# Loads reordered at the start of a hybrid encoder layer, and three quarters of w_out cast into DRAM ahead of use

**Profile.** One profiled execution on the slowest core, in us unless ns is written; L12 is line 12 of the kernel. 1 busy time (PEld: TensorE's weight loads), 2 busy tenths in 40 slices (PEclk: granted clock), 3 DMA queues, 4 the chain that ended last, 5 costly groups with the idle time before them and its releaser, 6 DMA issues.

```text
span 2048.8 us, 37650 instructions; the slowest of 8 cores (2023.4 to 2048.8 us)
## 1 busy us (share of the span) xinstructions
PE 1860.5 (91%) x14704; PEld 1069.0 (52%) x14704; DVE 734.8 (36%) x1478; ACT 473.5 (23%) x752; POOL 242.1 (12%) x265
## 2 busy tenths in 40 slices
PE   2985999999999788699989999999999999999995
PEld 1763767766775444244445444454545454444542
DVE  3632344334433243135102332415151523324158
ACT  2642444444444444022100000000000000000004
POOL 1031111112112641100100000000000000000000
PEclk9998999999999899899999999999999999999998
DMA  8569376556646452950776264453453553635204
GB/s 193 191 127 127 52 83 73 61 73 70 71 64 67 43 74 76 229 68 1 120 107 82 42 83 68 57 83 56 69 83 42 83 70 54 83 56 68 42 1 185
DMA packets 264627, 167.74 MB, mean 82 GB/s; under 512 B 130769, under 2 KB 253361, under 8 KB 259576
## 3 DMA queue, kind: packets, MB, share of 16 engines
q0 software_dynamic: 237056, 114.07, 44.7%
q1 hardware_dynamic: 27400, 51.26, 7.6%
HBM read 257.89 MB, written 21.45 MB: 136 GB/s over the span
## 4 chain that ended last, share of the span: by engine, by line
PE 79%; DMA 7%; DVE 5%; issue 4%; ACT 3%; POOL 2%; DVEq 0%; ACTq 0%; POOLq 0%; SPq 0%
PE score L865 16%; PE score L868 16%; PE bank L884 16%; PE bank L613 6%; PE bank L626 3%; PE score L839 3%; PE bank L741 3%; PE bank L839 2%; DMA wv<-w_in 2%; PE bank L597 2%; DMA wgu<-w_up 2%; PE score L699 2%; POOL ut L1526 1%; PE bank L768 1%; DMA ktm<-ck 1%
## 5 line engine op out<-in xcount | busy, mean ns | idle before, releaser
L865 PE MATMUL score<-abT,wgu 128*128 128x512 bf16 (+1 forms) x2112 | 368.8, 328 | 15.6 <-DMA wgu<-w_up 9.7
L868 PE MATMUL score<-abT,wgu 128*128 128x512 bf16 (+1 forms) x2112 | 364.7, 326 | 0.0
L884 PE MATMUL bank<-wd,actT 128*128 128x512 bf16 x1584 | 344.3, 379 | 11.2 <-DVE hres L1401 7.3
L1377 DVE TENSOR_TENSOR actT<-score,sgt 128x512 bf16<-128x512 f32 x132 | 73.7, 558 | 632.5 <-ACT sgt L1067 632.5
L1401 DVE TENSOR_TENSOR hres<-bank,hres 128x512 f32<-128x512 f32 x396 | 271.7, 691 | 69.4 <-PE bank L884 68.8
L865 PEld LDWEIGHTS score<-abT,wgu 128*128 128x128 bf16 x2112 | 179.2, 98 | 191.4 <-issue 22.1
L1067 ACT ACTIVATE sgt<-score 128x512 f32<-128x512 f32 x132 | 64.7, 490 | 916.7 <-PE score L868 916.7
L868 PEld LDWEIGHTS score<-abT,wgu 128*128 128x128 bf16 x2112 | 178.9, 98 | 166.1
L884 PEld LDWEIGHTS bank<-wd,actT 128*128 128x128 bf16 x1584 | 153.9, 98 | 198.4 <-issue 15.0
L981 ACT ACTIVATE pt<-score,cols 128x1024 bf16<-128x1024 f32 x128 | 141.9, 1113 | 202.0 <-PE score L699 105.4
L1567 POOL DMA_DIRECT2D wgu<-w_gate x22 | 25.2, 1147 | 746.8 <-PE score L868 592.9
(11 more groups left out here) (252 smaller groups left out, 1697.3 us busy)
## 6 DMA issues: line engine op xcount, KB each, us to landing
wgu<-w_gate POOLq DMA_DIRECT2D x22, 1024.0 KB, 9.6
wgu<-w_up POOLq DMA_DIRECT2D x22, 1024.0 KB, 13.7
wd<-w_down POOLq DMA_DIRECT2D x11, 2048.0 KB, 12.8
xs<-xin SPq DMA_DIRECT2D x17, 1024.0 KB, 6.2
w<-w_in POOLq DMA_DIRECT2D x28, 512.0 KB, 8.0
y<-hres SPq DMA_DIRECT2D x9, 1024.0 KB, 3.9
ktm<-ck POOLq DMA_DIRECT2D x16, 512.0 KB, 5.9
vc<-cv POOLq DMA_DIRECT2D x16, 512.0 KB, 9.0
```

The lines of the kernel that those rows point to most:

```text
L865: mm = pe.matmul(bkf(bA)[:, 0:n], lhsT=wgu[pair % 2][:, c, 0, sub * 128:(sub + 1) * 128], rhs=n2T[:, c, c0:c0 + n], start=(c == 0), stop=( ...
L868: mm = pe.matmul(bkf(bB)[:, 0:n], lhsT=wgu[pair % 2][:, c, 1, sub * 128:(sub + 1) * 128], rhs=n2T[:, c, c0:c0 + n], start=(c == 0), stop=( ...
L884: mm = pe.matmul(bkf(b), lhsT=actT[g % 2][:, i, tt * 128:(tt + 1) * 128], rhs=wd[g % 2][:, i, cb * 512:(cb + 1) * 512], start=(i == 0), st ...
L1377: dve.tensor_tensor(out=actT[g % 2][:, i, c0:c0 + n], in0=bkf(b)[:, 0:n], in1=sgt[k[0] % 2][:, 0:n], op=ALU.mult).then_inc(free[b], 1)
```

**Timings so far.**

| | us |
|---|---|
| time, median of 3 runs | 2229.29 (2049.24 to 2237.71) |
| the profiled execution, its own time | 2049.85 |
| its span, slowest core | 2048.8 (cores 2023.4 to 2048.8) |
| TensorE busy | 1860.5 (91%) |
| VectorE busy | 734.8 (36%) |
| ScalarE busy | 473.5 (23%) |
| GpSimd busy | 242.1 (12%) |

**Task.**

```python
def _project(h, g_mix, w_in):
    proj = _rmsnorm(h, g_mix) @ w_in
    u = proj[..., :POOL_WIDTH]                      # 1024 columns; q, k, v: 1024 each
    ...
        k_all = jnp.concatenate([cache_k[l].astype(k_s.dtype), k_s], axis=1)   # 16 + 2048 cached rows + 64
        v_all = jnp.concatenate([cache_v[l].astype(v_s.dtype), v_s], axis=1)
        b_s = _diff_attention(q_s, k_all, v_all, bias, mask, lam, g_subln[l], lambda_init)
        h_s = h_s + jnp.concatenate([a_s, b_s], axis=-1) @ w_out[l]            # w_out 2048 x 2048
        h_s = _swiglu(h_s, g_ffn[l], w_gate[l], w_up[l], w_down[l])            # D_FF 5632
```

**Patch.**

- SyncE's queue: the norm gain and four token tiles are requested ahead of the small parameters, into four token buffers in place of three (the fourth lies in space that is free at that stage). VectorE's and ScalarE's work on the small parameters moves from ahead of the first tile to tile 2, and the bias tables on TensorE from tile 1 to tile 3.
- GpSimd's queue: head 0's cached keys are requested at tiles 3 and 5, not behind the last tile; the broadcast of six heads' bias rows (rscr) moves from there to head 0, and w_pool to head 3.
- Four transfers, one in each of heads 1 to 4, cast 512 rows of w_out's columns 512 to 2047 from float32 into a bfloat16 tensor in DRAM; wo[1] to wo[3] are loaded from that tensor.

```diff
+    wo16 = nc.dram_tensor("wo16", [D, 1536], BF16, kind="Internal")
...
-    NXS = 3
+    NXS = 4
...
-            if n == 1:
+            if n == 3:
                 tables()
...
-        act.wait_ge(s_lam1, 1)
-        act.activation(out=lamt[:, 2:4], in_=lamt[:, 0:2], func=AF.Exp).then_inc(s_lam2, 1)
...
+            if n == 2:
+                act.wait_ge(s_lam1, 1)
+                act.activation(out=lamt[:, 2:4], in_=lamt[:, 0:2], func=AF.Exp).then_inc(s_lam2, 1)
...
             if n == 2:
+                tables_in()
+            if n == 4:
                 tables_out()
...
+            if x in (2, 3):
+                cache_k(0, x - 2)
...
         for s in range(2):
-            cache_k(0, s)
             cache_v(0, s)
-        pool.dma_start(out=rscr.ap()[2:8], in_=bass.AP(r8d, 2 * LTOT, [[LTOT, 6], [0, 128], [1, LTOT]])).then_inc(d_rscr2, 16)
-        pool.dma_start(out=wp[:], in_=w_pool.ap().rearrange("g (cc p) d -> p g cc d", p=128)).then_inc(d_wp, 16)
...
+        wo16_v = wo16.ap().rearrange("(c p) n -> p c n", p=128)
+
         def wo_issue(cb):
-            pool.dma_start(out=wo[cb][:], in_=w_out_v[:, :, cb * 512:(cb + 1) * 512]).then_inc(d_wo[cb], 16)
+            src = wo16_v[:, :, (cb - 1) * 512:cb * 512] if cb else w_out_v[:, :, 0:512]
+            pool.dma_start(out=wo[cb][:], in_=src).then_inc(d_wo[cb], 16)
...
                 if kind == "q" and lab[2:] == (0, 0):
+                    if lab[1] == 1:
+                        pool.dma_start(out=rscr.ap()[2:8], in_=bass.AP(r8d, 2 * LTOT, [[LTOT, 6], [0, 128], [1, LTOT]])).then_inc(d_rscr2, 16)
+                    elif lab[1] == 4:
+                        pool.dma_start(out=wp[:], in_=w_pool.ap().rearrange("g (cc p) d -> p g cc d", p=128)).then_inc(d_wp, 16)
+                    if 2 <= lab[1] < 6:
+
+                        r = 512 * (lab[1] - 2)
+                        pool.dma_start(out=wo16.ap()[r:r + 512, :], in_=w_out.ap()[r:r + 512, 512:2048]).then_inc(d_wc, 16)
                     masked(lab[1])
...
         pool.wait_ge(*gone[("ot", 7, 1)])
+        pool.wait_ge(d_wc, 64)
         for cb in range(1, 4):
             wo_issue(cb)
...
     def sp_program():
         sp.dma_start(out=xs[0][:], in_=xin.ap()[R_SAMP:R_SAMP + 128, :]).then_inc(d_xs[0], 16)
-        with nc.allow_non_contiguous_dma(reason="tiny param loads"):
-            sp.dma_start(out=cols[:, C_PSC:C_PSC + 8], in_=pool_scale.ap().rearrange("(c p) -> p c", p=128)).then_inc(d_par, 16)
-        sp.dma_start(out=g_sb[:], in_=gsub.ap().partition_broadcast(128)).then_inc(d_par, 16)
-        sp.dma_start(out=lamv[:].rearrange("p a b -> p (a b)"), in_=lam_in.ap().rearrange("a b -> (a b)").partition_broadcast(128)).then_inc(d_par, 16)
-        sp.dma_start(out=tab[0:32, :], in_=relb.ap()).then_inc(d_oh, 16)
-        sp.dma_start(out=oh[:], in_=ohd.ap()).then_inc(d_oh, 16)
...
-        x_load(1)
         sp.dma_start(out=gbc[:], in_=gmix.ap().partition_broadcast(128)).then_inc(d_g, 16)
-        x_load(2)
+        for n in range(1, NXS):
+            x_load(n)
+        with nc.allow_non_contiguous_dma(reason="tiny param loads"):
+            sp.dma_start(out=cols[:, C_PSC:C_PSC + 8], in_=pool_scale.ap().rearrange("(c p) -> p c", p=128)).then_inc(d_par, 16)
+        sp.dma_start(out=g_sb[:], in_=gsub.ap().partition_broadcast(128)).then_inc(d_par, 16)
+        sp.dma_start(out=lamv[:].rearrange("p a b -> p (a b)"), in_=lam_in.ap().rearrange("a b -> (a b)").partition_broadcast(128)).then_inc(d_par, 16)
+        sp.dma_start(out=tab[0:32, :], in_=relb.ap()).then_inc(d_oh, 16)
+        sp.dma_start(out=oh[:], in_=ohd.ap()).then_inc(d_oh, 16)
```

More of the change, by code:

```diff
@@ L315, in build_program @@
     kv23 = sb("kv23", [128, 2, 4608], BF16)
-    norm_base = at[0] - 9216
+    norm_base = at[0] - 18432
     at[0] = norm_base
@@ L320, in build_program @@
     wv2 = sb("wv2", [128, 16, 256], BF16)
-    xs.append(sb("xs2", [128, D], F32))
+    xs += [sb(f"xs{i}", [128, D], F32) for i in (2, 3)]
     xb = [sb(f"xb{i}", [128, D], BF16) for i in range(2)]
@@ L335, in build_program @@
     assert at[0] <= 123 * K
-    at[0] = norm_base + 9216
+    at[0] = norm_base + 18432
     PT = [sb(f"pt{i}", [128, 1024], BF16) for i in range(4)]
@@ L420, in build_program @@
     s_fsq, s_fb, s_frt, s_frs, s_y = sem("fin_squared"), sem("fin_mean"), sem("fin_rms"), sem("fin_rstd"), sem("y_ready")
-    d_y, d_gH = sem("d_y"), sem("d_gH")
+    d_y, d_gH, d_wc = sem("d_y"), sem("d_gH"), sem("d_w_out_cast")
     use, gone = {}, {}
@@ L1106, in dve_program @@
         dve.memset(cols[:, C_SEPS:C_SEPS + 1], SUBLN_EPS).then_inc(s_cdve, 1)
[L1107 to L1120, removed]
         dve.memset(st_tm[:], 0.0).then_inc(s_st0, 1)
         dve.memset(kv01[:, :, 2192:4532].rearrange("p a (t d) -> p a t d", d=130)[:, :, :, 128:129], 1.0)
-        dve.memset(values_of(2)[:, :, 128:129], 1.0)
         def tables_out():
@@ L1139, in tables_out, with tables_in @@
             dve.tensor_copy(out=stateT[:, 1, :, :], in_=st[:, :, 32:48]).then_inc(free[b], 1)
+        def tables_in():
+            dve.wait_ge(d_par, 48)
+            dve.tensor_tensor(out=lamv[:, 0, :], in0=lamv[:, 0, :], in1=lamv[:, 1, :], op=ALU.mult)
+            mark(dve.tensor_tensor(out=lamv[:, 2, :], in0=lamv[:, 2, :], in1=lamv[:, 3, :], op=ALU.mult))
+            dve.reduce_sum(out=lamt[:, 0:1], in_=lamv[:, 0, :], axis=AX.X)
+            dve.reduce_sum(out=lamt[:, 1:2], in_=lamv[:, 2, :], axis=AX.X).then_inc(s_lam1, 1)
+            dve.wait_ge(s_lam2, 1)
+            mark(dve.tensor_tensor(out=lamt[:, 4:5], in0=lamt[:, 3:4], in1=lamt[:, 2:3], op=ALU.subtract))
+            dve.tensor_scalar(out=cols[:, C_NEGLAM:C_NEGLAM + 1], in0=lamt[:, 4:5], scalar1=-LAMBDA_INIT, scalar2=None, op0=ALU.add)
+            dve.tensor_scalar(out=g_sb[:], in0=g_sb[:], scalar1=1.0 - LAMBDA_INIT, scalar2=None, op0=ALU.mult)
+            dve.memset(tab[32:33, :], NEG)
+            mark(dve.memset(zer[:], 0.0))
+            dve.wait_ge(d_oh, 32)
+            dve.tensor_scalar(out=ohc[:, 0, :], in0=zer[:], scalar1=oh[:, OH_FAR:OH_FAR + 1], scalar2=None, op0=ALU.add)
+            dve.tensor_scalar(out=ohc[:, 1, :], in0=zer[:], scalar1=oh[:, OH_FB:OH_FB + 1], scalar2=None, op0=ALU.add).then_inc(s_oh, 1)
         dve.wait_ge(d_g, 16)
@@ L1292, in cache_out @@
             dve.tensor_copy(out=kcT[s][:, g3 * 1024:g3 * 1024 + n], in_=bkb(b)[:, 0:n]).then_inc(free[b], 1)
+        dve.memset(values_of(2)[:, :, 128:129], 1.0)
         dve.memset(values_of(3)[:, :, 128:129], 1.0)
@@ L1433, in w_issue, with cache_k, cache_v @@
             pool.dma_start(out=wsl[i % NW][:], in_=wsrc[i]).then_inc(d_w[i % NW], 16)
+        def cache_k(h, s):
+            if h < 8:
+                pool.dma_start(out=ktm[s][:, 0:16, :], in_=ck.ap()[s, 0:2048, h, :].rearrange("(t p) d -> p t d", p=128)).then_inc(d_k[s], 16)
+                pool.dma_start(out=ktm[s][0:16, 16, :], in_=ck.ap()[s, 2048:2064, h, :]).then_inc(d_k[s], 16)
+        def cache_v(h, s):
+            if h < 8:
+                pool.dma_start(out=vc[s][:, 0:16, 0:128], in_=cv.ap()[s, 0:2048, h, :].rearrange("(t p) d -> p t d", p=128)).then_inc(d_v[s], 16)
+                pool.dma_start(out=vc[s][0:16, 16, 0:128], in_=cv.ap()[s, 2048:2064, h, :]).then_inc(d_v[s], 16)
         for x, n in enumerate(STORED):
```

**Estimate beforehand.** It took TensorE to bound heads 1 to 4, and to work in cadence with ScalarE and VectorE in the projections. Terms -14 - 3 + 2 - 10 - 3 + 2 = -26 us took 2049.8 us to about 2023 us, range 2004 to 2046.

**Outcome.** New time over old: 0.9942, so faster.

| | before | after |
|---|---|---|
| median of 6 runs, us | 2233.5 (2047.35 to 2305.33) | 2038.19 (2032.47 to 2040.86) |
| ratio, after to before | | 0.9942, 95% interval 0.9924 to 0.9960 |
| the profiled execution, its own time | 2049.85 | 2040.11 |
| its span, slowest core | 2048.8 (core 3) | 2039.1 (core 0) |
| mean span of the eight cores | 2037.5 | 2026.0 |

Four of the six runs of before had a die at a lower granted clock, so the ratio compares the runs without that. It says 0.6% faster, 11.9 us of 2047.35, where the forecast had 26 us. The mean span moved by the same amount, 11.5 us.

A forecast was written before the change was run, and what follows sets the result against it.

The forecast's parts named there:

- head 0's cached keys: Head 0: requesting the keys at tiles 3 and 5 removes TensorE's 16.4 us wait; counted as 14 us saved.
- the w_out part less its copies: Output projection and heads 1 to 4: 10 us off the late-slice wait, less 2 us for the cast copies.
- 3 us of faster clock: After the late-slice and key waits: less time lost to TensorE's slower clock, 3 us back.
- the bias tiles: Head 0: bias tiles and cached values still arrive then, so 14 us was taken of the 16.4 us key wait.
- The late w_out slices: Output projection: half the bytes read makes 24.47 us 12 to 16 us; TensorE's 17.3 us wait shrinks by some 10 us.
- The cast copies: Heads 1 to 4: four copies, 12 MB read and 6 MB written, add 2 us, since TensorE bounds these heads.
- the rival that they would hold up weight slices, keys and values for 66 us: Copies queued ahead: four waits of 16.4 us, kernel about 2088 us; chance of slower by over 2%: 0.03.
- Token tiles, the fourth buffer, the small parameters: Projections: fourth buffer hides part of a 15.32 us tile wait, 3 us saved; one more tile beside wv adds 2 us.

The follow-up runs named there:

- the whole reordered start: The kernel after without the cast copies, w_out's slices loaded as before; ratio 0.9970 to the kernel before, 6.1 us faster.
- w_out part alone: The kernel before with only the four cast copies and wo[1] to wo[3] loaded from the bfloat16 tensor; ratio 0.9976, 4.9 us faster.

**Why the prediction was wrong.**

The direction was right, and so was the forecast that the change would stay within 2%; the size, 26 us, was over double of what came, 11.9 us (interval 8.2 to 15.6 us; 7.4 us in a second measurement on another chip). Three terms of the sum were too large: head 0's cached keys, 14 us forecast and 5.3 us measured; the w_out part less its copies, 8 us forecast and 4.9 us measured; and 3 us of faster clock, of which hardly any came. These shortfalls, 8.7, 3.1 and 3 us, cover the difference of 14 us.

**The main cause: the cached keys were counted at 14 us and are worth 5.** The step that failed: TensorE's wait of 16.4 us on head 0's cached keys, read on the profiled core, was taken for what the kernel would get back, less 2 us for what would come behind it. With the keys' requests moved alone the kernel took 0.9974 of the time before (0.9955 to 0.9994), 5.3 us less (1.2 to 9.2 us); with the whole reordered start 0.9970, 6.1 us less. The mechanism was right: no core waits on the keys any more. The size was wrong for two reasons.

The first: the wait was read on one core, the slowest, of one execution. In that same trace of before the eight cores waited 10.6, 3.0, 5.1, 16.4, 3.4, 10.7, 3.1 and 8.9 us on the keys, 7.7 us on the mean. Cores 3, 1 and 4 of before, waits of TensorE in head 0:

```profile
PE bank L669 <- DMA ktm<-ck: 16.4, 1, 16.4
```

```profile
PE bank L613 <- DMA w<-w_in: 8.6, 1, 8.6
PE bank L669 <- DMA ktm<-ck: 3.0, 2, 1.7
```

```profile
PE bank L613 <- DMA w<-w_in: 10.0, 1, 10.0
PE bank L669 <- DMA ktm<-ck: 3.4, 2, 2.1
```

A core with a short key wait gains less, and the kernel ends with its slowest core. Taking each core's own wait off its own span leaves core 5 last, at 2047.3 - 10.7 = 2036.6 us: 12.2 us even if nothing came back. In another execution with the keys loaded as before, on a second chip, four cores waited 14.8 to 19.8 us and four 2.3 to 3.1 us, and they were partly other cores. So the 16.4 us was near the top of a wait that is short on other cores. The profiled execution itself was a long one too: it took 2049.85 us with a mean span of the cores of 2037.5 us, where on the second chip the compared runs of before took 2035.3 to 2049.1 us, median 2044.7, with a mean span of 2028.6 us. Whether the chip or the execution makes that difference is not known.

The second: about half of the wait came back even on the mean of the cores. In the compared runs on the second chip, moving the keys alone took 4.0 us off the mean span of the cores, where the traces with the keys loaded as before show a mean wait of 7.7 and 9.6 us. The traces of single executions show what took its place in head 0. One part is head 0's probabilities, for which VectorE adds bias tiles that have not been there: 1.7 us on the mean with the keys moved alone and 2.5 us in after, none before. Core 2 of after, waits of TensorE, VectorE and GpSimd from 140 us:

```profile
PE bank L742 <- ACT pt L981: 9.0, 1, 9.0
```

```profile
DVE score L1204 <- POOL bt L1490: 18.0, 1, 18.0
```

```profile
POOL bt L1490 <- DMA bm<-rscr: 12.8, 1, 12.8
```

GpSimd waits for the bias load, VectorE for GpSimd, and TensorE 9.0 us for the probabilities behind them. The forecast named the bias tiles and allowed 2 us, which is about right for the mean and far too little for a core like this one. The other part the forecast did not have: pauses of TensorE, in the middle of a sum, with no semaphore that it waits for. In head 0 they are 3.4 us on the mean of the cores before, 6.4 us with the keys moved alone and 4.1 us in after; the last section has what the traces show of them.

**The late w_out slices: 10 us forecast off the wait, 4.5 us measured.** The forecast was that half of the bytes read means 12 to 16 us to the first late slice in place of 24.47; it took 19.38 us on the slowest core, and the wait fell from 14.2 to 9.7 us on the mean of the cores. Against kernels with float32 slices on its own chip the wait fell by 6 to 7 us (from 14.8 and 15.6 to 8.8 us, and from 14.9 to 8.1 us), still less than 10. The w_out part alone made the kernel 4.9 us faster (0.9976, 0.9955 to 0.9996), its own cast copies paid for. The step that failed is again one core's row, and with it that the slice was priced as if only its own bytes took the time. The 24.47 us were the long end: on the mean of the cores that slice landed after 21.3 us before and 16.8 us in after. And SyncE's queue had requested the residual rows shortly before, and they were still arriving: the slowest of the transfers on them took 25.9 us to land. Core 3 of before, SyncE's queue and GpSimd's (start us, us, line, what):

```profile
805.47 0.40 SPq L1683 DMA_DIRECT2D hres<-xin  x1
811.31 0.40 SPq L1686 DMA_DIRECT2D hres<-xin  x1
811.77 0.70 SPq L1687 DMA_DIRECT2D hres<-xin  x1
827.69 0.35 SPq L1689 DMA_DIRECT2D gbcF<-g_ffn  x1
```

```profile
828.30 3.46 POOL L1511 DMA_DIRECT2D wo<-w_out  x3 [23.84 <-DVE abT L1264]
```

9 MB of residual rows, and 1 MB of the norm gain just ahead of the slice, keep the DMA engines busy (a share of 1.08 from 828 to 852.8 us), and halving the slice's reads leaves those bytes as they are. With the last 5 MB of residual rows and the gain requested behind the first late slice, that slice landed after 10.5 us in place of 16.8 on the mean, and the wait on it was 3.4 us in place of 9.7: that shows the sharing. The output projection was not shorter for it (132.0 us, against 134.0 and 132.3 us with the change as it is), since VectorE then waited 31.7 to 36.6 us for the rows. This agrees with the Trainium skill, "DMA: Bandwidth & Descriptors", the section "Queues, rings and completion order": each DMA engine takes turns between the queue rows that have work for it, a packet at a time. The runs here show that a transfer on one queue lengthens one on another, and not the turns.

**The cast copies: 2 us forecast, about 2 us measured.** With the copies made and not used the kernel measured 0.9978 of before against 0.9970 with the reordered start alone, 1.6 us, with intervals that overlap. In the traced executions heads 1 to 7 took 0.9 us more in after than in before, and up to 6.0 us more between a kernel with copies and one without on the same chip. They came out small, and the rival that they would hold up weight slices, keys and values for 66 us did not happen: in heads 1 to 7 of after TensorE shows no wait on a weight slice, a key or a value.

**Token tiles, the fourth buffer, the small parameters: 3 us off and 2 us on forecast, about 1 us measured.** The reordered start is 0.8 us better than the keys alone, less than the intervals resolve. The late token tile is gone (ScalarE waited 1.5 to 10.7 us on tiles between 50 and 150 us before, and not at all after), but the projections end at 138.9 us on the mean against 140.3. The wv load held where it was: the chain has it for 44.70 us and had it for 45.38. That the small parameters went behind it, and that TensorE got its first tiles earlier, only moved its wait: on core 0 the first wait for a tile is 15.0 us in place of 29.4, and 11.5 us on wk are new.

**The clock: 3 us counted, hardly any came.** TensorE had a 12.3 us wait on the late slice in place of 17.3, and the granted clock fell to its lower level (0.5, which is 1.2 GHz) during either. Once TensorE worked again it stayed there for 4.5 us more (core 0 of after), 5.1 us before, and the 32 matmuls behind the wait took 9.27 us, 9.58 before. In head 0 TensorE's work took 86.3 us on the mean before, 86.1 us in after and 85.9 us with the keys moved alone, so no return shows there either; only the trace of the reordered start alone has 84.3 us.

What stays open: TensorE's wait on the SwiGLU weights of the second and third pair is 17.7 and 14.5 us on cores 0 and 1 of after, and 12.3 at most before. On the slowest core of before and on that of after, in order of time:

```profile
1007.75 3.61 PE L865 MATMUL score<-abT,wgu 128*128 128x512 bf16 x16 [1.25 <-DMA wgu<-w_up]
...
1047.65 6.10 PE L865 MATMUL score<-abT,wgu 128*128 128x512 bf16 x16 [8.40 <-DMA wgu<-w_up]
```

```profile
994.77 1.87 PE L866 MATMUL score<-abT,wgu 128*128 128x512 bf16 x4 [8.14 <-DMA wgu<-w_up]
...
1037.55 6.11 PE L866 MATMUL score<-abT,wgu 128*128 128x512 bf16 x15 [9.58 <-DMA wgu<-w_up]
```

The second pair kept TensorE 8.14 us in place of 1.25, and that core lost there 7 us of what it had gained; on the mean it is 9.6 us against 8.5, and 9.8 in a second execution of the same kernel. The change does not touch these loads. With the copies unused it was 10.1 us, with the w_out part alone 7.3 us and with the reordered start alone 7.6 us. These are single executions; that this wait is a part of what was given back is not shown.

**What to carry to other kernels.**

Before pricing a wait by the profiled core, read the same row on every core: a wait that only some cores have is worth at most what its removal takes off the next slowest core, and less where something else stands close behind it. Price a transfer together with what the other queues have in flight when it starts: halving its own bytes takes off only its own share of the engines' time.

**What the runs showed of the hardware that was not expected.**

TensorE stands still in the middle of a group of matmuls, without anything in the trace that it waits for, while bulk transfers fill the DMA engines. Core 2 of the kernel with the later residual rows, TensorE in order of time:

```profile
406.78 0.73 PE L614 MATMUL bank<-w,xO 128*128 128x128 bf16 x10
412.62 0.82 PE L614 MATMUL bank<-w,xO 128*128 128x128 bf16 x6 [5.11 <-issue]
```

Ten of the sixteen matmuls of one sum, then 5.11 us of nothing, then the other six; no semaphore stands between them. The DMA share from 398 to 414 us is near 1 in all slices. The cast copies are one such load: summed over 240 to 790 us, the idle time of this kind ahead of matmuls of this line is 2.9 us a core on the mean in after and 2.8 us in its second execution, 2.0 us with the copies unused, 1.4 us with the w_out part alone, and 0.5, 0.7 and 0.4 us in the kernels without copies (before, reordered start alone, keys alone). That is about the size of what the copies cost. But the copies are not needed for it: in head 0 of before, which has none, single pauses of up to 7.3 us stand while the cached keys and values, the bias rows (rscr) and w_pool arrive, and with the keys moved alone six of the eight cores have one of 6.7 to 9.2 us. Where the bias rows and w_pool are requested later as well and no copies run, head 0 has 1.2 us of it on the mean.

The traces tie these pauses to the loading of instructions. The DMA queues of the window from 407.5 to 412.7 us, same core:

```profile
q0 software_dynamic: 793, 0.54, 93.1%
q1 hardware_dynamic: 310, 0.16, 14.7%
q8 instruction: 1, 0.02, 1.1%
```

The one packet of q8, 16 KB, lies from 410.3 to 411.2 us, and TensorE goes on 1.4 us later. In the eight traces together, 130 to 790 us, there are 71 such pauses of over 1.5 us. All 71 end 0.8 to 1.6 us after the end of a 16 KB packet of q8; as these packets come about 60 to a core in that stretch, some 23% would be expected to have one within 2.5 us by chance. Most of these packets stop nothing. No run moved or delayed them, so what makes one late is read from the busy DMA engines around it and not shown by an experiment.

The second is the wait on the keys itself: with the same program and the same place of the request it is 2.3 to 5.1 us on some cores and 8.9 to 19.8 us on others, and which cores are the long ones changes between executions (3.4 us on core 4 in one, 16.0 us in another). The keys of one sequence come as two transfers, 512 KB and, for the last 16 rows, 4 KB, and it is the small one that decides: on the cores with the short wait it landed 9.4 to 11.1 us after its request, on those with the long wait 16.7 to 31.1 us. On core 3 of before the 512 KB were there after 11.7 us and the 4 KB after 24.7 us, the piece of 24.66 us in the chain of waits. What makes the small transfer late was not tried.
